# K and Q tiles of the attention projections take turns, with one PSUM bank for Q tiles and one for their sums

### What does this kernel compute?

```python
def rmsnorm(x, g):
    y = x * lax.rsqrt(jnp.mean(x * x, axis=-1, keepdims=True) + EPS)
    return y * g

def head_rms(a, g):
    return a * lax.rsqrt(jnp.mean(a * a, axis=-1, keepdims=True) + EPS) * g

def att_qkv(h, w_in, qg, kg):          # h: rmsnorm(x), 1024 features; 16 heads of 64
    q, k, v = jnp.split(h @ w_in, 3, axis=-1)
    return head_rms(q, qg), head_rms(k, kg), v
```

### Which lines change?

K and Q units alternate, from the third tile on: k0, k1, q0, k2, q1, k3, and so on to q5, k7, q6, q7. The host lays out the weights in that order. K tiles keep their two pairs of banks. Q tiles 0 to 6 all use bank 6, the last uses bank 1; K sums use banks 4 and 5, Q sums bank 7. A Q tile waits until the Q tile before it is normalised. The sums of the tile before are made ahead of the third block of products in a K tile, ahead of the fifth in a Q tile. The first V tiles take banks 0, 2, 3, 1. The loops of ScalarE, VectorE and GpSimd over the 16 tiles stay as they are, by the new order. The diff, with the places that only rename left out:

```diff
--- before.py
+++ after.py
@@ -63,6 +63,7 @@
 U_OUT1 = U_V1 + KT
 U_FFN1 = U_OUT1 + KT
 N_UNITS = U_FFN1 + 3 * NFT
+QK_ORDER = [("k", 0), ("k", 1)] + [x for m in range(KT - 2) for x in (("q", m), ("k", m + 2))] + [("q", 6), ("q", 7)]
 GAM = [1.0 - 2.0 ** (-5.0 - h) for h in range(RH)]
 
 
@@ -1485,41 +1486,57 @@
     e_st = [sem(f"qkv_k_stored{i}") for i in range(2)]
     k_sum, k_rm, k_root, k_nw = (sem("tok_" + x) for x in ("sums", "mean", "root", "newton"))
 
+    def is_k(n):
+        return QK_ORDER[n][0] == "k"
+
+    def place(kind, m):
+        return QK_ORDER.index((kind, m))
+
     def e_tile(n):
 
-        return (W, V_KG, KH, KL, n) if n < KT else (CQ, V_QG, QHI, QLO, n - KT)
+        kind, m = QK_ORDER[n]
+        return (W, V_KG, KH, KL, m) if kind == "k" else (CQ, V_QG, QHI, QLO, m)
 
     def e_bank(n):
-        return 2 * (n % 2) if n < KT else n % 4
+        kind, m = QK_ORDER[n]
+        return 2 * (m % 2) if kind == "k" else 6 if m < KT - 1 else 1
 
     def e_bank_used(n):
 
-        return n - 1 if n < KT else (n - KT) // 2 + KT - 1 if n < KT + 4 else n - 3
+        kind, m = QK_ORDER[n]
+        if kind == "k":
+            return place("k", m - 2) + 1
+        return place("q", m - 1) + 1 if m < KT - 1 else place("k", KT - 2) + 1
+
+    def e_sum_bank(n):
+        return 4 if is_k(n) else 7
+
+    def e_stored(n):
+
+        return 16 * sum(is_k(i) for i in range(n % 2, n, 2))
+
+    def v_bank(n):
+        return (0, 2, 3, 1)[n % 4]
 
     def e_chunks(n, bank):
-        return two(bank) if n < KT else [(bank, 0, CQ)]
+        return two(bank) if is_k(n) else [(bank, 0, CQ)]
 
     def e_products(n, bank):
-        return two(bank) if n < KT else [(bank, 0, CQ_WIDE)]
+        return two(bank) if is_k(n) else [(bank, 0, CQ_WIDE)]
 
     def e_ps(n, bank):
-        return pair(bank) if n < KT else PS[:, bank, 0:CQ]
+        return pair(bank) if is_k(n) else PS[:, bank, 0:CQ]
 
     def e_view(n, t):
-        return v2(t) if n < KT else t[:, 0:CQ]
-
-    SUMS_AT = 2
+        return v2(t) if is_k(n) else t[:, 0:CQ]
 
     def s5_pe(pe):
         def sums(n):
             pe.wait_ge(e_sq, n + 1)
-            if n >= 2:
-                pe.wait_ge(e_rm, n - 1)
-            if n == 1:
-                pe.wait_ge(n_rm, NQ1.q + 1)
-                pe.wait_ge(k_rm, 1)
-            w = e_tile(n)[0]
-            for bank, c0, cw in e_chunks(n, 4 + 2 * (n % 2)):
+            same = [i for i in range(n) if is_k(i) == is_k(n)]
+            if same:
+                pe.wait_ge(e_rm, same[-1] + 1)
+            for bank, c0, cw in e_chunks(n, e_sum_bank(n)):
                 mm = pe.matmul(PS[:, bank, 0:cw], head_ones, SQK[n % 2][:, c0:c0 + cw], start=True, stop=True)
             mm.then_inc(e_sum, 1)
 
@@ -1531,13 +1548,16 @@
 
         pe.wait_ge(f_res, KT + 5)
         for n in range(2 * KT):
-            if n >= 2:
+            if n >= 3:
                 pe.wait_ge(e_kn, e_bank_used(n))
+            if n == 2:
+                pe.wait_ge(n_rm, NQ1.q + 1)
+                pe.wait_ge(k_rm, 1)
 
             def between(k, n=n):
                 if n == 0:
                     operand(pe, NQ1)(k)
-                elif k == SUMS_AT:
+                elif k == (2 if is_k(n) else 4):
                     sums(n - 1)
 
             fm_tile(pe, U_K1 + n, FH, FL, e_products(n, e_bank(n)), between)
@@ -1549,10 +1569,11 @@
             if n == 1:
                 sums(2 * KT - 1)
             if n < 4:
-                pe.wait_ge(e_kn, e_bank_used(2 * KT + n))
+                pe.wait_ge(e_kn, (place("k", KT - 2), place("k", KT - 1), place("k", KT - 1), 2 * KT - 1)[n] + 1)
             else:
                 pe.wait_ge(e_v, n - 3)
-            tm_tile(pe, U_V1 + 2 * g, FH, FL, PS[0:VT_ROWS, n % 4, 0:2 * P], t * VT_ROWS, VT_ROWS, t == NT5 - 1)
+            tm_tile(pe, U_V1 + 2 * g, FH, FL, PS[0:VT_ROWS, v_bank(n), 0:2 * P], t * VT_ROWS, VT_ROWS,
+                    t == NT5 - 1)
 
     def s5_act(act):
         def square(n):
@@ -1611,7 +1632,7 @@
                 dve.wait_ge(e_nw, 3 * n)
             if n == 0:
                 dve.wait_ge(n_rm, NQ1.q + 1)
-            dve.scalar_tensor_tensor(e_view(n, EM[:, :]), e_ps(n, 4 + 2 * (n % 2)), 1.0 / DH, e_view(n, EPW[:, :]), ALU.mult,
+            dve.scalar_tensor_tensor(e_view(n, EM[:, :]), e_ps(n, e_sum_bank(n)), 1.0 / DH, e_view(n, EPW[:, :]), ALU.mult,
                                      ALU.add).then_inc(e_rm, 1)
 
         def norm_eps():
@@ -1628,8 +1649,8 @@
             if n >= 2:
                 dve.wait_ge(e_lo, n - 1)
                 dve.wait_ge(e_q8, n - 1)
-                if n - 2 < KT:
-                    dve.wait_ge(e_st[n % 2], 16 * (n // 2))
+                if is_k(n - 2):
+                    dve.wait_ge(e_st[n % 2], e_stored(n))
             dve.scalar_tensor_tensor(e_view(n, KN[n % 2][:, :]), e_ps(n, e_bank(n)), vec[:, gain:gain + 1],
                                      e_view(n, ER[:, :]), ALU.mult, ALU.mult).then_inc(e_kn, 1)
 
@@ -1638,7 +1659,7 @@
             if n == 0:
                 dve.wait_ge(m_z, 6)
             dve.wait_ge(e_kn, n + 1)
-            if n < KT:
+            if is_k(n):
                 op = dve.tensor_copy(KN8[:, m, :], KN[n % 2][:, 0:NSM])
             else:
                 for e in range(2):
@@ -2162,7 +2183,8 @@
     units = [lru[0:2], kv[0:2], lru[2:3], kv[2:4], lru[3:4], kv[4:6], stationary_units(wi[:, 0:256]),
              stationary_units(wi[:, 2048:2560]), stationary_units(wi[:, 1024:1536]), stationary_units(w_out_rec[0])]
     units += ffn_units(w_ffn_gate[0], w_ffn_up[0], w_ffn_down[0], 2)
-    units += [stationary_units(wa[:, D:2 * D]), stationary_units(wa[:, 0:D]), moving_units(wa[:, 2 * D:3 * D]),
+    wk, wq = stationary_units(wa[:, D:2 * D]), stationary_units(wa[:, 0:D])
+    units += [np.stack([(wk if kind == "k" else wq)[m] for kind, m in QK_ORDER]), moving_units(wa[:, 2 * D:3 * D]),
               stationary_units(w_out_att[0])]
     units += ffn_units(w_ffn_gate[1], w_ffn_up[1], w_ffn_down[1], 1)
     weights = np.ascontiguousarray(np.concatenate(units, axis=0))
```

More of the change, by code:

```diff
@@ L1596, in values @@
                 act.wait_ge(k_nw, 3)
-            act.activation(VT[:, t, 2 * P * g:2 * P * (g + 1)], PS[0:VT_ROWS, n % 4, 0:2 * P], ACT.Identity, bias=0.0,
+            act.activation(VT[:, t, 2 * P * g:2 * P * (g + 1)], PS[0:VT_ROWS, v_bank(n), 0:2 * P], ACT.Identity, bias=0.0,
                            scale=TR_[0:VT_ROWS, t:t + 1]).then_inc(e_v, 1)
@@ L1667, in s5_pool @@
             w, _, hi, lo, m = e_tile(n)
-            if n < KT:
+            if is_k(n):
                 pool.wait_ge(e_kn, n + 1)
-                pool.dma_start(a["k_new"][:, n, :], KN[n % 2][:, :]).then_inc(e_st[n % 2], 16)
+                pool.dma_start(a["k_new"][:, m, :], KN[n % 2][:, :]).then_inc(e_st[n % 2], 16)
             pool.wait_ge(e_hi, n + 1)
@@ L2038, in _ @@
             for i in range(2):
-                sp.wait_ge(e_st[i], 16 * KT // 2)
+                sp.wait_ge(e_st[i], e_stored(2 * KT + i))
             sp.wait_ge(e_vst, 16)
@@ L2108, in _ @@
             for i in range(2):
-                pool.wait_ge(e_st[i], 16 * KT // 2)
+                pool.wait_ge(e_st[i], e_stored(2 * KT + i))
             for n in range(NU_):
```

### Where does the old version spend its time?

The page is one execution under the profiler, slowest core; times in us unless marked ns, Lnnn a source line. Parts: engine busy times, 40 slices in busy tenths (PEclk is TensorE's granted clock), DMA queues, the critical chain, the costliest instruction groups (busy, mean ns, idle before and its releaser), DMA issues.

```text
span 1326.1 us, 20098 instructions; the slowest of 8 cores (1306.4 to 1326.1 us)
## 1 busy us (share of the span) xinstructions
PE 1194.6 (90%) x8584; PEld 1129.1 (85%) x8584; DVE 680.5 (51%) x1015; ACT 483.6 (36%) x722; POOL 80.5 (6%) x107
## 2 busy tenths in 40 slices
PE   1777989999999999999999999999798696789998
PEld 0767878986799999999999999988797474679998
DVE  4848532454656544422444444366622352488873
ACT  4653442531243222211222223333333363367751
POOL 0000000010000000000000000022100120002210
PEclk9879898998999999999999999999799697989999
DMA  8211004240033322222222222232253735358781
GB/s 224 81 32 36 17 33 141 66 153 16 1 104 97 95 80 80 80 80 80 80 80 81 80 81 79 64 99 99 79 169 118 235 90 141 109 204 260 234 256 57
DMA packets 37961, 138.95 MB, mean 105 GB/s; under 512 B 4696, under 2 KB 5752, under 8 KB 36976
## 3 DMA queue, kind: packets, MB, share of 16 engines
q1 hardware_dynamic: 33440, 118.60, 29.1%
q0 software_dynamic: 4432, 19.07, 4.7%
HBM read 131.70 MB, written 5.95 MB: 104 GB/s over the span
## 4 chain that ended last, share of the span: by engine, by line
PE 77%; DVE 9%; ACT 5%; DMA 5%; issue 3%; SPq 0%; POOL 0%; DVEq 0%; ACTq 0%
PE psum L357 34%; PE psum L1263 11%; PE psum L391 9%; PE psum L368 8%; PE psum L370 3%; PE psum L954 2%; PE psum L1756 2%; DMA att_bias<-c_bias 2%; DMA x_all<-x_all 1%; PE psum L678 1%; DVE w_lo L334 1%; ACT w_hi L328 1%; PE psum L940 1%; PE psum L1731 1%; DMA w_raw<-weights 1%
## 5 line engine op out<-in xcount | busy, mean ns | idle before, releaser
L334 DVE TENSOR_TENSOR w_lo<-w_raw,w_hi 128x1024 fp32r<-128x1024 f32 x192 | 238.1, 1244 | 179.6 <-ACT w_hi L328 177.9
L328 ACT ACTIVATE w_hi<-w_raw 128x1024 fp32r<-128x1024 f32 x192 | 201.4, 1051 | 127.4 <-PE psum L1263 79.4
L357 PE MATMUL psum<-f_hi,w_hi 128*128 128x300 f32 (+1 forms) x896 | 206.2, 305 | 3.5 <-DVE qk_normed L1633 3.5
L357 PE MATMUL psum<-f_hi,w_lo 128*128 128x300 f32 (+1 forms) x896 | 201.6, 300 | 0.0
L357 PE MATMUL psum<-f_lo,w_hi 128*128 128x300 f32 (+1 forms) x896 | 200.5, 299 | 0.0
L357 PEld LDWEIGHTS psum<-f_hi,w_hi 128*128 128x128 f32 x896 | 150.2, 191 | 6.4 <-DVE qk_normed L1633 5.3
L357 PEld LDWEIGHTS psum<-f_lo,w_hi 128*128 128x128 f32 x896 | 150.1, 191 | 0.1
L357 PEld LDWEIGHTS psum<-f_hi,w_lo 128*128 128x128 f32 x896 | 149.3, 190 | 0.0
L368 PE MATMUL psum<-h_queries,w_hi 128*128 128x368 f32 x304 | 86.8, 363 | 3.0 <-DVE ffn_narrow_gate L1427 3.0
L1263 PE MATMUL psum<-ffn_hi,w_hi 128*128 128x300 f32 x352 | 77.3, 301 | 0.0
L1263 PE MATMUL psum<-ffn_hi,w_lo 128*128 128x300 f32 x352 | 77.0, 300 | 0.0
(11 more groups left out here) (314 smaller groups left out, 2291.8 us busy)
## 6 DMA issues: line engine op xcount, KB each, us to landing
w_raw<-weights SPq DMA_DIRECT2D x192, 512.0 KB, 4.0
att_bias<-c_bias POOLq DMA_DIRECT2D x32, 206.2 KB, 3.5
smp_kt<-cache_kt SPq DMA_DIRECT2D x8, 640.0 KB, 10.4
smp_v<-cache_v SPq DMA_DIRECT2D x20, 256.0 KB, 5.5
x_all<-x_all SPq DMA_DIRECT2D x4, 1032.0 KB, 14.0
x_need<-x_need SPq DMA_DIRECT2D x1, 2400.0 KB, 13.8
causal<-c_causal POOLq DMA_DIRECT2D x1, 2400.0 KB, 14.0
x_res<-x_need POOLq DMA_DIRECT2D x1, 2400.0 KB, 10.0
```

The costliest lines, as they stand in the source:

```text
L328: act.activation(WHS[WS_[i]][:, :], RAWS[RS_[i]][:, :], ACT.Copy).then_inc(w_hi, 1)
L334: dve.tensor_tensor(WLS[WS_[i]][:, :], RAWS[RS_[i]][:, :], WHS[WS_[i]][:, :].bitcast(F32), ALU.subtract).then_inc(w_lo, 1)
L357: mm = pe.matmul(PS[:, bank, 0:w], st[s][:, k * P:(k + 1) * P], mv[:, k, c0:c0 + w], start=(n == 0 and x == 0), stop=(n == KT - 1 and x == 2))
```

### What were the times without the change?

| what | value |
|---|---|
| time, median of 3 runs | 1326.9 us (1323.19 to 1372.92) |
| the profiled execution's own time | 1327.87 us |
| its span, on the slowest core | 1326.1 us (all cores 1306.4 to 1326.1) |
| busy share: PE, DVE, ACT, POOL | 90%, 51%, 36%, 6% |
| chain that ended last: PE, DVE, ACT, DMA, issue | 77%, 9%, 5%, 5%, 3% |
| granted TensorE clock, mean of the span | 0.951 |
| K tiles, first to last product with the gain | 867.0 to 926.5 us |
| Q tiles, the same | 931.8 to 964.7 us |
| TensorE busy, 882 to 914 us (K) | 30.26 of 32 us |
| TensorE busy, 945 to 955 us (Q) | 6.46 of 10 us, at clock 1.00 |
| granted clock in 930 to 935, 935 to 940, 940 to 945 us | 0.50, 0.54, 1.00 |
| from one product with the gain to the next Q tile's mean | 2.5 us (932.19 to 934.70 us) |

### What was predicted before the run?

A loop through VectorE and ScalarE, not TensorE alone, was taken to bound the stage. Plus 2 us for late K sums, minus 1 us for squares and minus 2 us for V tiles summed to minus 1 to 2: 1325 us, between 1318 and 1332.

### Faster or slower?

Change in run time: +0.69%.

The changed kernel takes 1332.67 us (median of 7 runs, 1330.36 to 1336.91), the kernel before 1326.9 us (median of its runs beside them). The ratio of the two is 1.0069, with a 95% interval of 1.0044 to 1.0093: slower by 6 to 12 us, most likely 9, within 2%. 1325 us, between 1318 and 1332, had been forecast.

What follows compares the result with a forecast made beforehand.

Steps and rivals of the forecast that it cites:

- The loop through VectorE and ScalarE sets the pace whatever the order of tiles: K and Q stage: one K and one Q tile together still cost about 13.2 us of loop, in any order.
- TensorE's share: K and Q stage: TensorE needs 11.3 of 13.2 us for a K and a Q tile, so it isn't the limit.
- K tiles no longer wait for the squares, minus 1 us: Alternating K and Q tiles: K tiles no longer wait for the squares, minus 1 us.
- The K sums come late behind the single Q bank, plus 2 us for six pairs: Alternating pairs: K sums end after the mean could have begun; signals some 0.3 us late, in six pairs plus 2 us.
- The lower clock as a rival: New hole of about 2 us per pair: repeated clock falls double tile times, about 1340 us; over 2% slower given 0.03.
- V tiles start earlier against the loop, minus 2 us: Stage end: fourth V tile about 1.4 us behind the last normalised Q, about 3.3 us before; minus 2 us.

### Why was the prediction wrong?

- **The main cause.** The kernel became about 9 us slower (1332.67 us), where 1 to 2 us faster had been forecast. The K tile's mean had to wait for sums that TensorE made only after the single Q bank was freed, and the clock, which fell in the holes of that same wait, made the wait longer: the stretch from the freed bank to the end of the sums took 2.64 us at the full clock and up to 4.94 us at the lower one. The stage from the first to the last product with the gain went from 97.4 to 106.4 us. With the K sums made ahead of the wait for the bank, and nothing else changed, it took 96.4 and 96.1 us, and the kernel was level with the kernel before: 1315.7 against 1316.8 us on the middle one of four cores of one die, where the changed kernel took 1326.5 us.
- **The loop through VectorE and ScalarE sets the pace whatever the order of tiles: right.** Normalised tile, high part, rounding of a weight unit, low weights, next mean, root, Newton steps. With the wait gone a K and a Q tile together take 13.06 us, where 13.2 had been read from the kernel before. TensorE's share was read a little high, 11.3 us for a pair; it was busy for 10.8 to 11.1 of 13 us.
- **K tiles no longer wait for the squares, minus 1 us: right in size, partly by luck.** Without the wait for the bank the stage took 96.0 us (two banks that change roles) against 97.4 us. Of these 1.4 us the pairs gave 0.7 (13.06 us against 8.33 + 4.84 us, six times). The other 0.7 came from the last Q tile: in the kernel before its mean waited about 0.8 us for its sums, on seven of the eight cores, and it no longer did. The forecast doesn't name that.
- **The K sums come late behind the single Q bank, plus 2 us for six pairs: this is the step that failed, by its size.** The mechanism was named, but the delay was priced at the full clock for all six pairs. It measured 10 us. At the full clock it is even smaller than forecast: with 14 unused products in each hole the clock stayed at 1.00 on seven of eight cores, the stretch from the freed bank to the end of the sums was 2.63 us, and the stage took 97.3 us, 1.3 more than without the wait. In the changed kernel the stretch was 2.64 us in one pair and 3.84 to 4.94 us in the five others of the slowest core, against the 2.5 us after which the mean could have begun. The lower clock so added 9.1 us (106.4 - 97.3), a part to which the sum had given nothing.
- **The lower clock as a rival: it was named and given too little weight.** It had been written down as the strongest way to a slower kernel, with about 1340 us, for tiles that take twice as long. The clock did fall: 0.71, 0.84, 0.69 in stretches of 11 us, where K tiles had run at 1.00 before. But the reason given for its cost was wrong. Slow tiles alone cost next to nothing: with the sums moved, the clock still fell, to as little as 0.74 in a stretch of 13 us, and the stage took 96.0 to 96.7 us all the same. Only the 12 products and 4 sums on the chain cost, up to 2.3 us per pair when slow. The holes at the freed bank were 2.2 us each on average (13.3 us in six), as had been estimated. The kernel before had already shown 0.50 right after its products thinned out (930 to 935 us; the row that the forecast pointed to, 955 to 960 us, shows 0.67, a mix). An estimate with half of the pairs at the lower level would have given 3 x 2.3 = 7 us.
- **V tiles start earlier against the loop, minus 2 us: missed.** From the last product with the gain to the last V tile taken from PSUM it took 51.8 us before and 52.2 us after. The first V tile did start earlier (965.1 us on the slowest core, 8.5 us ahead of that product, where it had been 6.2). But the fourth, which had been forecast 1.4 us behind the last normalised Q tile, began 3.5 us behind it, 3.1 in the kernel before. Between them TensorE stood 1.9 us for the squares of the last Q tile and came out of it with a lower clock: 0.55 from 971 to 974 us. Where the clock stayed at 1.00, the whole stretch was 50.6 or 50.7 us: on two cores of the changed kernel, two of the one whose banks change roles and one of the one with filled holes. So about 1 of the 2 us is there to be had.

The Trainium skill says in "TensorE: Matmul & The Clock Gate", section "A second HAM failure mode: psum-queue depth-cycling", that a kernel which cycles through PSUM can idle so often between groups of products that the clock swings between its levels and throughput suffers. The trace agrees: the granted clock went 1.00, 0.69, 0.89 in three stretches of 11 us from 927 us on in the changed kernel, where TensorE waited up to 3.3 us for the bank in each pair; the cost, 9.1 us, came with it. The Trainium skill also says, in "Perfetto Trace Analysis", section "Matmuls", that independent groups should rotate through different banks, so that taking one out overlaps the next one's products. The runs agree: giving Q one bank in place of four, with the new order, raised TensorE's wait for a bank from 3.5 to 13.3 us, and two banks in turn brought the stage back to 96.0 us.

The chain rows of the slowest core of the changed kernel show the end of the stage (start us, us, what), with the sums of the last Q tile and the V tiles behind it, and two stretches of 3 us show its clock (third value from the end):

```profile
969.60 0.31 ACT qk_sq L1583
969.91 0.04 issue
969.96 0.58 PE psum L1540 x2
970.54 29.55 PE psum L392 x238
```

```profile
968.00:971.00 3.00, 1.12 (x9) 1.04 (x9) 2.47 (x6) 0.57 (x2) 0.00 (x0) 1.00 0.00 0
971.00:974.00 3.00, 3.00 (x18) 3.00 (x17) 2.40 (x8) 1.07 (x3) 0.58 (x1) 0.55 0.80 272
```

### What carries over to other kernels?

When TensorE is not the limit, ask of each of its small products that other engines wait for what stands ahead of it in program order: here one call placed behind a wait for a bank cost 10 us, and placed ahead of it nothing. Price such a stretch at both levels of the clock when the same change opens holes of 2 us in a stream of products. Less idle time on TensorE is no gain while a loop through two other engines sets the pace: a K and a Q tile took 13.06 us in turn, and 8.33 + 4.84 = 13.17 us one kind after the other.

### What did the runs show of the hardware that was not expected?

Two kernels had TensorE busy for nearly the same share of each 13 us pair, 10.8 us with the K sums moved and 11.1 us with the banks that change roles. In the first it stood still mostly once in a pair, for up to 2.2 us, and the clock fell in some pairs, to 0.87 in stretches of 13 us on core 5; in the second it stood still twice, for 1.3 and 0.6 us, and the clock stayed at 1.00 in the alternating part on every core. The share of busy time alone did not tell the two apart. With the holes filled (12.4 of 13 us) it stayed at 1.00 as well, but for one fall on one core. The waits of core 5 in the first kernel, between 886 and 900 us, and in the second:

```profile
PE psum L1540 <- ACT qk_sq L1586: 1.8, 1, 1.8
```

```profile
PE psum L358 <- DVE qk_mean L1642: 1.3, 1, 1.3
PE psum L1544 <- ACT qk_sq L1590: 0.6, 1, 0.6
```
